# Gate banks, update bank and the order of a gated linear recurrence

## The chip, the cores and the metric

One NeuronCore of one Trainium2 chip runs the whole program. It has five engines, each with its own in-order queue: PE (TensorE, matrix products into PSUM), DVE (VectorE), ACT (ScalarE), POOL (GpSimd) and SP (SyncE, which issues DMAs here). They run side by side and meet at semaphores: an instruction adds to one when it ends, and a wait holds its engine's queue until a count is reached. The metric is the time of one execution on the device in microseconds (us).

## The reference

The program is one layer of a diffusion backbone: 2048 tokens of width 1024, a prefix of 256 context tokens, one layer. A modulated norm and an input projection feed two groups of channels, a convolution module and a two-directional gated recurrence (HGRN2, 4 heads of 128 channels). Their outputs go through one output projection; then each of 16 experts takes its top 256 tokens. The change concerns the recurrence:

```python
def forget_gate(f_logits, lb):
    f = lb + (1.0 - lb) * jax.nn.sigmoid(f_logits)
    return split_heads(jnp.log(f)), split_heads(1.0 - f)

def step(state, xs):                       # one chunk of tokens
    qc, kc, vc, gc = xs                    # kc = 1 - f, gc = log f
    b = jnp.cumsum(gc, axis=2)
    b_last = b[:, :, -1:, :]
    k_dec = kc * jnp.exp(b_last - b)
    new_state = jnp.exp(b_last)[..., 0, :, None] * state + einsum('bhck,bhcv->bhkv', k_dec, vc)
    o_inter = einsum('bhtk,bhkv->bhtv', qc * jnp.exp(b), state)
    scores = einsum('bhtk,bhsk,bhtsk->bhts', qc, kc, decay)   # decay = exp(b_t - b_s), s <= t
    return new_state, o_inter + einsum('bhts,bhsv->bhtv', scores, vc)
```

It runs forward over the tokens and backward over the reversed tokens; the context prefix gives the start states. Each head's output is then normed by its mean square, scaled and multiplied by `silu(g)` (the readout).

## The kernel before, in words

The stages follow one another: modulation, input projection with the convolution module, the recurrence (`heads_stage`, L813), output projection, selection, experts. Only `heads_stage` is touched.

It takes the heads one after the other. A head has 10 units, written in `UNITS` (L818): units 0 and 1 are the context in the two directions (256 tokens, two tiles of 128, no output), units 2 to 9 are segments of 512 tokens (four tiles), forward and backward in turn. A unit passes through all engines, and every engine's queue is written by hand as a loop over iterations i = 0 to 9, in which the engine works on units i - 2 to i + 3 at once:

- PE `project` (L1463): the gate's logits of unit i + 3, 24 bf16 matmuls (three products of high and low halves, eight blocks of the width) into the one bank `pj`. Its first one waits for the weights' low half (`w_lo`) and for ACT's tanh of the unit before (`th_ok`), which empties the bank.
- ACT `gate` (L1110): G = tanh of half the logits. DVE `forget` (L1271): G = G * lh0 + lh1, which is f. ACT `logs` (L1118): E = Ln(G). POOL `keep` (L1047): KK = 1 - G.
- DVE `sums` (L1280): the running sum B of E (a scan), the values sm at block ends, and the differences. ACT `exps` (L1126): their exponentials into E, B and se.
- POOL `decay_k` (L1056): five products, first the diagonal blocks of KX, then KK, then three cross blocks of KX. DVE `decay_q` (L1308): E = q * E; `decay_q_start` (L1318): QI.
- PE `transposes` (L1476) of KK into `pk`, and ACT `turn` (L1143) to KT. PE `score` (L1485): 16 matmuls of 32 columns into `pat`. DVE `mask` (L1330): the scores under the triangle `msk` into AT.
- PE `update` (L1499): per tile KT x v into `pu`, two banks in turn. DVE `chain` (L1342): copies the last state to slot 0 of S (a memset for the context), then state after state through the tiles.
- PE `output` (L1515): four matmuls v x AT and four S x QI into `po`. DVE `collect` (L1358).
- The readout of the last four units of a head runs in iterations 9 to 12, which are 9 of the head and 0 to 2 of the next, with later steps up to iteration 4: ACT `squares`, PE `mean`, ACT `mean_log`, `inverse_root`, `half_tanh`, `cast`; POOL `normed`, `low`; DVE `gated`, `read`. The text calls an iteration that holds steps of it a readout iteration.

In PE's queue of iteration i (L1546) twelve projections of unit i + 3 alternate with four updates of unit i and eight outputs of unit i - 1; then come the mean and the transposes of unit i + 1, and the other twelve projections beside the first twelve scores of unit i + 1. The PSUM banks are all eight in use: `pu` 2, `po` 2, `pj`, `pk`, `pat`, `hpm`.

The weights of the next head are split into two bf16 halves by ACT (cast, L1108) and DVE (subtract, L1265) at the end of iterations 6 and 7; `project` of the next head's unit 0 stands in iteration 7, of unit 1 in iteration 8. Heads 1 and 2 share one loop body; 0 and 3 are written out.

Of the kernel before, what the change touches and what calls it, by code (L numbers as in the profile page):

```python
# [812 lines left out]
def heads_stage(nc, K, I, scr, GW_):  # L813
# [10 lines left out]
    CHAIN = sum((TC if s < 0 else SEG) // P + 1 for _, s in UNITS)  # L824
# [32 lines left out]
    def C(h, i):  # L857
        h, i = at(h, i)
        return h * CHAIN + sum(tiles(j) + 1 for j in range(i))

# [9 lines left out]
    with nc.cleanup_on_exit(), ExitStack() as ctx:  # L870
# [16 lines left out]
        S = m.sb("S", [P, 2, ST + 1, P])  # L887
        sm = m.sb("sm", [P, 2, ST, SMW])
        se = m.sb("se", [P, 2, ST, SMW])
        lh = m.sb("lh", [P, 2, 2])  # L890
        ngh = m.sb("ngh", [P, 1])
        segm = m.sb("segm", [P, SEG])
        msk = m.sb("msk", [P, 2, SEG])
        sqb = m.sb("sqb", [P, 2, SEG])
        rsb = m.sb("rsb", [P, 2, SEG])
# [5 lines left out]
        pu = [m.ps(f"pu{i}", [P, SEG]) for i in range(2)]  # L901
        po = [m.ps(f"po{i}", [P, SEG]) for i in range(2)]
        pj, pk, pat, pm = m.ps("pj", [P, SEG]), m.ps("pk", [P, SEG]), m.ps("pat", [P, SEG]), m.ps("hpm", [P, SEG])
# [6 lines left out]
        pj_ps, th_ok, f_ok, kk_ok, lf_ok, b_ok = (m.sem("pj_ps"), m.sem("hth_ok"), m.sem("f_ok"), m.sem("kk_ok"),  # L910
                                                  m.sem("lf_ok"), m.sem("b_ok"))
# [15 lines left out]
        lpm = [pm, pj, pm, pj]  # L927
# [37 lines left out]
        with nc.Block() as block:  # L965
# [67 lines left out]
            def _(pool):  # L1033
# [8 lines left out]
                for d, sign in ((0, 1), (1, -1)):  # L1042
                    mv = msk[:, d, :].rearrange("p (t j) -> p t j", j=P)
                    nc.gpsimd.affine_select(out=mv, in_=mv, compare_op=ALU.is_ge, fill=0.0, base=0,
                                            pattern=[[0, ST], [sign, P]], channel_multiplier=-sign).then_inc(msk_ok, 1)

                def keep(h, i):  # L1047
                    h, i = at(h, i)
                    p, n = i % 2, size(i)
                    wait(pool, f_ok, U(h, i) + 1)  # L1050
# [3 lines left out]
                    nc.gpsimd.tensor_scalar(KK[:, p, 0:n], G[:, p, 0:n], -1.0, 1.0, ALU.mult, ALU.add).then_inc(kk_ok, 1)  # L1054
# [20 lines left out]
                def normed(r, j):  # L1075
                    wait(pool, rs_ok, r * NSEG + j + 1)
                    nc.gpsimd.tensor_tensor(of[:, j], of[:, j], rsb[:, j % 2], ALU.mult).then_inc(y_ok, 1)
# [26 lines left out]
            def _(act):  # L1104
# [5 lines left out]
                def gate(h, i):  # L1110
# [5 lines left out]
                    nc.scalar.activation(G[:, p, 0:n], pj[:, 0:n], ACT.Tanh, scale=0.5).then_inc(th_ok, 1)  # L1116
# [1496 lines left out]
```

## Time and profile before

| | |
|---|---|
| median of 3 runs | 2402.62 us (2401.71 to 2403.46) |
| profiled execution | 2400.17 us, span 2398.5 us |
| PE busy | 2214.4 us, 92% of the span |
| DVE busy | 1577.6 us, 66% |
| ACT busy | 1037.6 us, 43% |
| POOL busy | 544.5 us, 23% |
| chain that ended last | PE 42%, DVE 1%, the experts' matmuls (L89 to L91) 27% of it |

The span is the time from the first to the last instruction of the profiled execution. Busy shares are averages over stages that differ much; the chain that ended last covers the experts at the end of the program and says nothing of the recurrence, which ends at 1015.2 us on PE. What the recurrence waits for is read from views of that stretch alone.

### The profile page before, as it was taken

The page shows a single profiled execution, that of the slowest core. Times are in us where ns is not written, and L with a number is a line of the kernel's source. Part 1 is how long each engine was busy: PE and PEld are TensorE (multiplying, and loading weights), DVE is VectorE, ACT ScalarE, POOL GpSimd, SP SyncE. Part 2 cuts the span into 40 slices and gives each one's busy share as a digit, 9 for nine tenths or more (in the row PEclk, how much of TensorE's full clock was granted, in tenths as well). Part 3 has the DMA queues.
Part 4 walks back from the last instruction along what each step waited for, and adds up shares of the span by engine and source line. Part 5 has one row for each costly group of instructions (what it writes and reads, how often), then busy time and mean ns, then how long its engine had stood idle before and what let it go on. Part 6 is the DMA issues. An engine that isn't in the chain of part 4 may idle for free. (4 is left out here: it accounts for less than half of the span.)

```text
span 2398.5 us, 38684 instructions
## 1 busy us (share of the span) xinstructions
PE 2214.4 (92%) x14739; PEld 1497.4 (62%) x14885; DVE 1577.6 (66%) x2275; ACT 1037.6 (43%) x1333; POOL 544.5 (23%) x567
## 2 busy tenths in 40 slices
PE   7799999998999898869985799999999999999995
PEld 3344444444878786735552777777777777777773
DVE  2749999784768776732336566666666666666666
ACT  3511011455565656534443344444444444444444
POOL 1610001013545455313333111110111010111111
PEclk9899999999999999989996899999999999999998
DMA  8431002543012110364433676767766666667776
GB/s 333 84 80 36 18 23 88 160 139 110 14 45 56 35 55 23 113 197 159 156 123 141 221 245 217 232 212 232 230 226 236 226 221 225 230 221 234 227 237 263
DMA packets 219907, 379.23 MB, mean 158 GB/s; under 512 B 42915, under 2 KB 80803, under 8 KB 219309
## 3 DMA queue, kind: packets, MB, share of 16 engines
q1 hardware_dynamic: 201678, 319.48, 39.7%
q0 software_dynamic: 16528, 56.47, 8.8%
q10 hardware_dynamic: 1616, 2.16, 0.3%
q8 instruction: 52, 0.85, 0.1%
q14 instruction: 33, 0.27, 0.0%
HBM read 314.49 MB, written 63.59 MB: 158 GB/s over the span
## 5 line engine op out<-in xcount | busy, mean ns | idle before, releaser
L89 PE MATMUL pgu<-xhi,mwhi 128*128 128x256 bf16 x2048 | 558.6, 273 | 0.0
L91 PE MATMUL pgu<-xhi,mwlo 128*128 128x256 bf16 x2048 | 558.5, 273 | 0.0
L90 PE MATMUL pgu<-xlo,mwhi 128*128 128x256 bf16 x2048 | 558.5, 273 | 0.0
L2351 DVE TENSOR_TENSOR mwlo<-mwst,mwhi 128x2048 bf16<-128x2048 f32 x187 | 426.8, 2282 | 0.0
L2248 ACT ACTIVATE mwhi<-mwst 128x2048 bf16<-128x2048 f32 x186 | 350.8, 1902 | 0.0
L2256 ACT ACTIVATE thb<-pgu 128x256 f32<-128x256 f32 x128 | 49.1, 384 | 547.7 <-PE pgu L91 547.7
L655 DVE SCALAR_TENSOR_TENSOR co<-u,taps,co 128x1984 f32<-128x1984 f32 (+22 forms) x120 | 234.1, 1951 | 3.7
L1472 PE MATMUL pj<-hhi,wst 128*128 128x512 bf16 (+1 forms) x606 | 209.9, 369 | 28.9 <-ACT G L1116 16.2
L2184 POOL TENSOR_TENSOR mpflag<-mpflag 1x1 f32<-1x1 f32 x46 | 37.5, 816 | 846.5 <-DVE ysb L2378 579.2
L2362 DVE SCALAR_TENSOR_TENSOR thb<-thb,pgu 128x256 f32<-128x256 f32 x128 | 53.8, 420 | 258.8 <-ACT thb L2256 258.8
L89 PEld LDWEIGHTS pgu<-xhi,mwhi 128*128 128x128 bf16 x2048 | 200.5, 98 | 24.6
L90 PEld LDWEIGHTS pgu<-xlo,mwhi 128*128 128x128 bf16 x2048 | 200.5, 98 | 24.5
L91 PEld LDWEIGHTS pgu<-xhi,mwlo 128*128 128x128 bf16 x2048 | 200.5, 98 | 23.3
L2521 PE MATMUL pd<-mwhi,flo 128*128 128x512 bf16 x511 | 193.7, 379 | 0.8
L2520 PE MATMUL pd<-mwlo,fhi 128*128 128x512 bf16 x497 | 188.4, 379 | 2.9 <-DVE flo L2370 1.4
L2519 PE MATMUL pd<-mwhi,fhi 128*128 128x512 bf16 x481 | 182.3, 379 | 4.2 <-DVE ysb L2378 4.1
L1494 PEld LDWEIGHTS pat<-E,KX 128*128 128x128 f32 x1024 | 151.2, 195 | 23.4 <-POOL KX L1070 8.5
L1494 PE MATMUL pat<-E,KX 128*128 128x32 f32 x1024 | 144.1, 251 | 12.7 <-POOL KX L1070 6.9
L1472 PEld LDWEIGHTS pj<-hhi,wst 128*128 128x128 bf16 x640 | 82.6, 129 | 52.5 <-issue 24.9
L1472 PE MATMUL pj<-hlo,wst 128*128 128x512 bf16 (+1 forms) x310 | 114.2, 369 | 0.9 <-ACT G L1116 0.9
L2378 DVE SCALAR_TENSOR_TENSOR ysb<-pd,gate,g 128x512 f32<-128x512 f32 x64 | 47.9, 748 | 84.5 <-PE pd L2521 84.5
L89 PE MATMUL pjob<-hhi,whi 128*128 128x512 bf16 x251 | 95.1, 379 | 0.3
(358 smaller groups left out, 4219.5 us busy)
## 6 DMA issues: line engine op xcount, KB each, us to landing
mwst<-in_w_gate SPq DMA_DIRECT2D x32, 2048.0 KB, 9.5
mwst<-in_w_up SPq DMA_DIRECT2D x32, 2048.0 KB, 8.1
mwst<-in_w_down SPq DMA_DIRECT2D x32, 2048.0 KB, 8.1
wst<-in_w_in SPq DMA_DIRECT2D x28, 512.0 KB, 6.2
big<-in_ada_w SPq DMA_DIRECT2D x5, 2048.0 KB, 17.9
s_rows<-row SPq DMA_DIRECT2D x16, 520.0 KB, 2.9
u<-in_ada_w SPq DMA_DIRECT2D x8, 1024.0 KB, 6.4
xt<-in_x SPq DMA_DIRECT2D x16, 512.0 KB, 4.4
```

The source lines that it names most:

```text
L89: nc.tensor.matmul(out, lh, rh, start=(first and k == 0), stop=False)
L90: nc.tensor.matmul(out, lh, rl, start=False, stop=False)
L91: ins = nc.tensor.matmul(out, ll, rh, start=False, stop=(last and k == n - 1))
L655: nc.vector.scalar_tensor_tensor(o, i, taps[:, c, k:k + 1], o, ALU.mult, ALU.add).then_inc(tap_ok, 1)
L1472: ins = nc.tensor.matmul(pj[:, 0:n], w, x, start=(mm == 0), stop=(mm == 3 * KD - 1))
L1494: ins = nc.tensor.matmul(pat[:, n * CH:(n + 1) * CH], KX[:, p, n * P:(n + 1) * P], E[:, p, n * CH:(n + 1) * CH], start=True, stop=True)
L2248: nc.scalar.activation(whi[:, b, ks], wst[:, b % NS, ks], ACT.Copy).then_inc(w_hi, 1)
L2351: nc.vector.tensor_tensor(wlo[:, b, ks], wst[:, b % NS, ks], whi[:, b, ks], ALU.subtract)\
L2362: nc.vector.scalar_tensor_tensor(thb[:, p], thb[:, p], 1.0, pgu[p][:, 0, :], ALU.add, ALU.mult)\
L2519: nc.tensor.matmul(pd[q % 2][:], fh, whi[:, 4 + c, k, :], start=(k == 0), stop=False)
L2520: nc.tensor.matmul(pd[q % 2][:], fh, wlo[:, 4 + c, k, :], start=False, stop=False)
L2521: last = nc.tensor.matmul(pd[q % 2][:], fl, whi[:, 4 + c, k, :], start=False, stop=(k == KD - 1))
```

## The change

In words, by engine:

- PSUM: `pu` becomes one bank and `pj` two. `project` of unit i now waits for the tanh of unit i - 2; `update` of unit i now waits until the whole chain of unit i - 1 is done.
- PE: in an iteration, four projections stand beside the updates, four beside the first four outputs, none beside the last four; the mean comes between the two halves of the outputs; sixteen projections stand beside the sixteen scores.
- Gate: `forget` is gone. `logs` takes lh0 and lh1 as scale and bias; `keep` computes (G - 1) * (-lh0), with -lh0 in a third column of lh.
- States: S holds four states for each of two units and two directions; the copy to slot 0 and the memset are gone, the first state of a context unit is a copy of `pu`.
- DVE's order in an iteration: mask, constants, decay_q, weight split, sums, chain, collect, decay_q_start, readout. Before: mask, decay_q, forget, collect, chain, sums, decay_q_start, readout, weight split, constants.
- ACT's weight split stands first in iterations 6 and 7. POOL's `normed` stands one iteration later and behind `keep`, and `rsb` has three buffers. The mask is 128 wide and read four times.

The core of the diff:

```diff
-        pu = [m.ps(f"pu{i}", [P, SEG]) for i in range(2)]
+        pu = m.ps("pu", [P, SEG])
+        pj = [m.ps(f"pj{i}", [P, SEG]) for i in range(2)]
...
-                    nc.gpsimd.tensor_scalar(KK[:, p, 0:n], G[:, p, 0:n], -1.0, 1.0, ALU.mult, ALU.add).then_inc(kk_ok, 1)
+                    nc.gpsimd.tensor_scalar(KK[:, p, 0:n], G[:, p, 0:n], -1.0, lh[:, d, 2:3], ALU.add, ALU.mult).then_inc(kk_ok, 1)
...
                         if there(i + 1, prev, cur, nxt):
                             decay_k(h, i + 1)
-                        for r, j in due(h, i, 10, prev, cur):
-                            normed(r, j)
                         if there(i + 2, prev, cur, nxt):
                             keep(h, i + 2)
+                        for r, j in due(h, i, 11, prev, cur):
+                            normed(r, j)
...
-                    wait(act, f_ok, U(h, i) + 1)
+                    wait(act, th_ok, U(h, i) + 1)
...
-                    nc.scalar.activation(E[:, p, 0:n], G[:, p, 0:n], ACT.Ln).then_inc(lf_ok, 1)
+                    nc.scalar.activation(E[:, p, 0:n], G[:, p, 0:n], ACT.Ln, bias=lh[:, d, 1:2], scale=lh[:, d, 0:1])\
+                        .then_inc(lf_ok, 1)
...
                     for i in range(NU):
+                        if nxt and i in (6, 7):
+                            split(h + 1, i - 6)
                         for r, j in due(h, i, 9, prev, cur):
...
                         if cur:
                             mask(h, i)
+                        if nxt and i in (7, 8):
+                            constants(h + 1, i - 7)
                         if there(i + 1, prev, cur, nxt):
                             decay_q(h, i + 1)
+                        if nxt and i in (6, 7):
+                            split(h + 1, i - 6)
                         if there(i + 2, prev, cur, nxt):
-                            forget(h, i + 2)
+                            sums(h, i + 2)
+                        if cur:
+                            chain(h, i)
                         if there(i - 2, prev, cur, nxt):
                             collect(h, i - 2)
-                        if cur:
-                            chain(h, i)
-                        if there(i + 2, prev, cur, nxt):
-                            sums(h, i + 2)
...
-                        wait(pe, th_ok, U(h, i))
+                        wait(pe, th_ok, U(h, i - 1))
...
-                        wait(pe, ch_ok, C(h, i - 1))
+                        wait(pe, ch_ok, C(h, i))
...
-                        for mm in range(12):
-                            if mm < ST:
-                                if cur:
-                                    update(h, i, mm)
-                            elif there(i - 1, prev, cur, nxt):
-                                output(h, i - 1, mm - ST)
+                        for mm in range(ST):
+                            if cur:
+                                update(h, i, mm)
                             if ahead:
                                 project(h, i + 3, mm)
-                        for r, j in due(h, i, 9, prev, cur):
-                            mean(r, j)
+                        for mm in range(2 * ST):
+                            if there(i - 1, prev, cur, nxt):
+                                output(h, i - 1, mm)
+                            if ahead and mm < ST:
+                                project(h, i + 3, ST + mm)
+                            if mm == ST - 1:
+                                for r, j in due(h, i, 9, prev, cur):
+                                    mean(r, j)
...
-                            if ahead and n < 12:
-                                project(h, i + 3, 12 + n)
+                            if ahead:
+                                project(h, i + 3, 2 * ST + n)
```

How the queues stand now. PE in a full iteration of the loop body, from the last outputs (po from QI and S) over the transposes (pk) to the first scores (pat), before:

```order
L1531 MATMUL po<-QI,S 128x128
L1472 MATMUL pj<-hhi,wst 128x512
L1531 MATMUL po<-QI,S 128x128
L1472 MATMUL pj<-hlo,wst 128x512
L1531 MATMUL po<-QI,S 128x128
L1472 MATMUL pj<-hhi,wst 128x512
L1482 MATMUL pk<-ident,KK 128x128 x4
L1472 MATMUL pj<-hhi,wst 128x512
```

The same place after:

```order
L1531 MATMUL po1<-AT,v 128x128
L1477 MATMUL pj1<-hhi,wst 128x512
L1531 MATMUL po1<-AT,v 128x128
L1477 MATMUL pj1<-hlo,wst 128x512
L1537 MATMUL po1<-QI,S 128x128 x4
L1487 MATMUL pk<-ident,KK 128x128 x4
L1477 MATMUL pj1<-hhi,wst 128x512
```

The four outputs from the states lost their projections, which stand beside the last scores instead.

DVE in a readout iteration, from the readout's last step (tg) over mask (AT) and decay_q (E) to the scan (B), before:

```order
L1376 SCALAR_TENSOR_TENSOR tg<-tg,gT 128x512
L1339 MEMSET hflag 1x1
L1340 COPY_PREDICATED AT<-msk,pat 128x512
L75 REGISTER_ALU
L1315 TENSOR_TENSOR E<-qT,E 128x512
L75 REGISTER_ALU
L1277 TENSOR_SCALAR G<-G,lh 128x512
L1366 COPY oT<-po0 128x512
L75 REGISTER_ALU
L1350 COPY S<-S 128x128
```

and after:

```order
L1385 SCALAR_TENSOR_TENSOR tg<-tg,gT 128x512
L1346 MEMSET hflag 1x1
L1348 COPY_PREDICATED AT<-msk,pat 128x512
L75 REGISTER_ALU
L1322 TENSOR_TENSOR E<-qT,E 128x512
L75 REGISTER_ALU
L1294 SCALAR_TENSOR_TENSOR B<-segm,E 128x512
```

Forget, collect (oT), the copy of S and the chain no longer stand between decay_q and the scan; collect and chain follow it.

ACT at the weight split of iteration 6 (wst from wst), behind the exponentials (se) before:

```order
L1141 ACTIVATE se<-sm 128x60
L75 ISA x2
L1108 ACTIVATE wst<-wst 128x1024
L75 REGISTER_ALU
L1116 ACTIVATE G<-pj 128x512
```

and after, ahead of the logarithm (E from G and lh):

```order
L1126 ACTIVATE G<-pj0 128x512
L75 ISA x2
L1118 ACTIVATE wst<-wst 128x1024
L1136 ACT_TABLE_LOAD
L1136 ACTIVATE E<-G,lh 128x512
```

The cast moved from the end of the iteration to its beginning.

## Rows read from the trace of the kernel before

**Rows 1.** Windows, recurrence by head: busy us (count) per engine, granted clock, DMA share.

```profile
573.20:676.80 103.60, 96.59 (x707) 83.25 (x719) 68.47 (x174) 58.96 (x84) 49.03 (x64) 0.97 0.07 20
676.80:789.50 112.70, 101.57 (x730) 86.43 (x741) 86.05 (x185) 66.78 (x101) 60.29 (x72) 0.97 0.18 49
789.50:903.90 114.40, 103.22 (x731) 87.88 (x742) 85.83 (x185) 66.88 (x102) 60.33 (x72) 0.96 0.17 47
903.90:1015.20 111.30, 98.03 (x675) 84.85 (x683) 82.37 (x175) 66.63 (x97) 56.25 (x66) 0.95 0.22 71
```

**Rows 2.** Groups of instructions by line, PE, 554:1022: busy, mean, idle before, releasers.

```profile
L1472 PE MATMUL pj<-hhi,wst 128*128 128x512 bf16 (+1 forms) x606 | 209.9, 369 | 28.9 <-ACT G L1116 16.2 <-DVE wst L1265 8.0 <-PEq L406 4.2
L1494 PE MATMUL pat<-E,KX 128*128 128x32 f32 x1024 | 144.1, 251 | 12.7 <-POOL KX L1070 6.9 <-issue 4.9
...
L1510 PE MATMUL pu<-v,KT 128*128 128x128 f32 x288 | 60.2, 300 | 3.0 <-ACT G L1116 2.2 <-ACT KT L1148 0.5
...
L1482 PE MATMUL pk<-ident,KK 128*128 128x128 f32 x144 | 22.4, 273 | 1.9 <-POOL KK L1066 1.9
```

**Rows 3.** Timeline of PE: start us, us, engine, line, operation, tiles, count, idle before.

```profile
863.43 0.38 PE L1526 MATMUL po<-AT,v 128*128 128x128 f32 x2
...
863.86 0.38 PE L1526 MATMUL po<-AT,v 128*128 128x128 f32 x2
...
868.92 0.30 PE L1494 MATMUL pat<-E,KX 128*128 128x32 f32 x2
...
869.28 0.30 PE L1494 MATMUL pat<-E,KX 128*128 128x32 f32 x2
...
989.76 1.06 PE L1531 MATMUL po<-QI,S 128*128 128x128 f32 x8
990.66 0.60 PE L1482 MATMUL pk<-ident,KK 128*128 128x128 f32 x4
991.10 3.72 PE L1494 MATMUL pat<-E,KX 128*128 128x32 f32 x32
994.65 1.14 PE L1510 MATMUL pu<-v,KT 128*128 128x128 f32 x8
```

**Rows 4.** Windows, one iteration each: undisturbed, with readout, with the weight wait.

```profile
624.90:635.80 10.90, 10.80 (x84) 10.08 (x85) 7.35 (x19) 5.79 (x8) 5.39 (x8) 1.00 0.09 26
823.60:836.30 12.70, 11.35 (x85) 10.10 (x86) 10.94 (x20) 7.28 (x12) 8.18 (x10) 1.00 0.10 21
881.10:894.90 13.80, 11.52 (x87) 10.74 (x86) 8.18 (x21) 6.46 (x12) 7.13 (x9) 0.75 0.14 38
```

**Rows 5.** Timeline of PE, after the weight wait.

```profile
883.86 0.39 PE L1472 MATMUL pj<-hhi,wst 128*128 128x256 bf16 x1 [2.28 <-DVE wst L1265]
```

**Rows 6.** Timeline of DVE, the readout iteration.

```profile
836.58 0.83 DVE L1376 SCALAR_TENSOR_TENSOR tg<-tg,gT 128x512 f32<-128x512 f32 x1 [1.48 <-ACT tg L1171]
...
837.97 2.98 DVE L1315 TENSOR_TENSOR E<-qT,E 128x512 f32<-128x512 f32 x1
840.87 1.27 DVE L1277 TENSOR_SCALAR G<-G,lh 128x512 f32<-128x512 f32 x1
...
844.52 2.20 DVE L1287 TENSOR_TENSOR_SCAN B<-segm,E 128x512 f32<-128x512 f32 x1
```

**Rows 7.** Lines L1277 and L1315 (forget, decay_q): count, ns min/median/max.

```profile
L1277 DVE TENSOR_SCALAR G<-G,lh x40: 392/842/1483, 563.6 to 989.4; 128x512 f32<-128x512 f32 x32, 128x256 f32<-128x256 f32 x8
...
L1315 DVE TENSOR_TENSOR E<-qT,E x32: 693/910/2976, 582.9 to 996.3; 128x512 f32<-128x512 f32 x32
```

**Rows 8.** Timeline of POOL, same iteration.

```profile
839.13 1.26 POOL L1063 TENSOR_TENSOR KX<-KK,B 128x512 f32<-128x512 f32 x1
...
841.82 1.96 POOL L1070 TENSOR_TENSOR KX<-KX,se 128x128 f32<-128x128 f32 x3
```

**Rows 9.** Timeline of ACT, same iteration.

```profile
837.05 1.28 ACT L1124 ACT_TABLE_LOAD   x1
...
847.77 0.63 ACT L1132 ACTIVATE E<-B 128x512 f32<-128x512 f32 x1 [3.11 <-DVE B L1297]
```

More of the change, by code:

```diff
@@ L823, in heads_stage @@
     SMW = 15
-    CHAIN = sum((TC if s < 0 else SEG) // P + 1 for _, s in UNITS)
+    CHAIN = sum((TC if s < 0 else SEG) // P for _, s in UNITS)
     READ = [2, 1, 3, 0]
@@ L858, in C, with state, start @@
         h, i = at(h, i)
-        return h * CHAIN + sum(tiles(j) + 1 for j in range(i))
+        return h * CHAIN + sum(tiles(j) for j in range(i))
+    def state(i, n):
+        return i % 2, i // 2 % 2, n
+    def start(i, n):
+        return state(i, n - 1) if n else state(i - 2, tiles(i - 2) - 1)
     def cross(d):
@@ L1158, in mean_log @@
                     wait(act, ms_ps, r * NSEG + j + 1)
-                    if j >= 2:
-                        wait(act, y_ok, r * NSEG + j - 1)
-                    nc.scalar.activation(rsb[:, j % 2], pm[:], ACT.Ln, bias=K["eps"][:, 0:1]).then_inc(ln_ok, 1)
+                    if j >= 3:
+                        wait(act, y_ok, r * NSEG + j - 2)
+                    nc.scalar.activation(rsb[:, j % 3], pm[:], ACT.Ln, bias=K["eps"][:, 0:1]).then_inc(ln_ok, 1)
                 def inverse_root(r, j):
                     wait(act, ln_ok, r * NSEG + j + 1)
-                    nc.scalar.activation(rsb[:, j % 2], rsb[:, j % 2], ACT.Exp, scale=-0.5).then_inc(rs_ok, 1)
+                    nc.scalar.activation(rsb[:, j % 3], rsb[:, j % 3], ACT.Exp, scale=-0.5).then_inc(rs_ok, 1)
                 def half_tanh(r, j):
@@ L1202, in one @@
                             cast(r, j)
-                        if nxt and i in (6, 7):
-                            split(h + 1, i - 6)
                         for r, j in due(h, i, 10, prev, cur):
@@ L1353, in chain @@
                     for n, t in enumerate(order(i)):
-                        wait(dve, ch_ok, done + n)
-                        nc.vector.scalar_tensor_tensor(S[:, d, n + 1, :], S[:, d, n, :], se[:, p, t, 8:9],
-                                                       pu[p][:, t * P:(t + 1) * P], ALU.mult, ALU.add).then_inc(ch_ok, 1)
+                        d, b, k = state(i, n)
+                        rows = pu[:, t * P:(t + 1) * P]
+                        wait(dve, ch_ok, C(h, i) + n)
+                        if UNITS[i][1] < 0 and n == 0:
+                            nc.vector.tensor_copy(S[:, d, b, k, :], rows).then_inc(ch_ok, 1)
+                        else:
+                            _, b0, k0 = start(i, n)
+                            nc.vector.scalar_tensor_tensor(S[:, d, b, k, :], S[:, d, b0, k0, :], se[:, p, t, 8:9], rows,
+                                                           ALU.mult, ALU.add).then_inc(ch_ok, 1)
                 def collect(h, i):
@@ L1390, in _ @@
                     constants(0, d)
-                forget(0, 0)
                 wait(dve, msk_ok, 2)
                 sums(0, 0)
-                forget(0, 1)
                 sums(0, 1)
@@ L1416, in one @@
                             gated(r, j)
-                        if nxt and i in (6, 7):
-                            split(h + 1, i - 6)
-                        if nxt and i in (7, 8):
-                            constants(h + 1, i - 7)
                         if not nxt and i == 8:
@@ L1530, in output @@
                         t = order(i)[n]
[L1531 removed]
+                        _, b, k = start(i, n)
+                        ins = nc.tensor.matmul(po[p][:, t * P:(t + 1) * P], S[:, d, b, k, :], QI[:, p, t * P:(t + 1) * P],
                                                start=False, stop=(n == ST - 1), skip_group_check=True)
```

63 lines of the change are left out of this document (28 added, 35 removed).

## The prediction

> **What bounds the kernel now.** The page puts PE at 92% busy, so I read first where PE is not working, then what its work costs. The recurrence (line 813 on) fills 573.2 to 1015.2 us, one stretch per head: 103.6, 112.7, 114.4 and 111.3 us, 442.0 in all, with DVE busy about 80 us and ACT about 65 of each [rows 1]. PE's groups of instructions by line tell the rest: before the projections (L1472) it sat idle 28.9 us, of which 16.2 waited for ACT's tanh of the single gate bank, 8.0 for DVE's split of the next head's weights, and 4.2 is the start of the stage, which stays; the updates between them (L1510) waited another 2.2 us for the same tanh. So 26.4 us hang on gate bank and weights (16.2 + 8.0 + 2.2). Before the scores (L1494) and transposes (L1482) PE waited 12.7 + 1.9 = 14.6 us, mostly for POOL's KX [rows 2].
>
> The timeline of PE prices the work. A bf16 projection beside an fp32 output repeats every 0.43 us; beside a score every 0.36. Bare, 4 outputs (two passes each, x8) take 0.90 us, so 0.225 each, and 16 scores 3.55, so 0.22 each [rows 3]. A projection thus costs its full 0.21 beside an output and less beside a score, where PE has few columns to move.
>
> Three iterations show three regimes [rows 4]. An undisturbed one takes 10.9 us at clock 1.00 with PE busy throughout. A full one with the previous head's readout takes 12.7 with PE busy 11.35 and DVE 10.94. In the third, 13.8 us, PE stood 2.28 us for the weight split [rows 5], and the granted clock of the stretch is 0.75: after the wait PE runs at the lower of its two levels (1.2 instead of 2.4 GHz) for a while. Over the four heads the clock is 0.97, 0.97, 0.96, 0.95 [rows 1]; (1 - clock) times length is 3.1 + 3.4 + 4.6 + 5.6 = 16.7 us of full-speed work lost, some of it while PE had nothing to do. I count 15.
>
> **The change part by part.**
>
> Two gate banks, and a wait on the tanh of two units back: project(i+3) no longer waits for gate(i+2). That tanh is two iterations old when asked for, so the wait is gone, not moved. The weight split goes to the front of iterations 6 and 7 on ACT and ahead of `sums` on DVE; ACT's cast and DVE's subtract then run while PE does a whole iteration before the projection that needs them. Together -26.4. What is late next on PE is the scores' inputs, below.
>
> Sixteen projections beside scores: 4 per iteration leave the outputs, where one adds 0.43 - 0.225 = 0.21 us, for the bare scores, where one adds 0.36 - 0.22 = 0.13. That is 0.08 x 4 = 0.32 us in each iteration with both scores and a projection ahead: 8 in each of the first three heads, 6 in the last, 30 x 0.32 = -9.7. Bounds: 0 (if the four outputs that are now bare cost 0.30 each) and -25 (if a projection beside a score cost nothing: 0.21 x 4 x 30).
>
> DVE loses `forget` (0.84 us in the median, 1.27 in the readout iteration shown) and the copy of S at the head of each chain, and `sums` moves ahead of `chain` [rows 6, 7]. Now scores wait for POOL's KX, which waits for ACT's exponentials, which wait 3.11 us for DVE's differences [rows 6, 8, 9]. In the readout iteration shown, `decay_q` ends at 840.95 (837.97 + 2.98), but the scan starts only at 844.52, behind forget, collect, copy and chain. ACT's Ln no longer needs forget: table load at 837.05 plus 1.28 plus 0.63 puts it at 839.0, so the scan can start at 841.0, 3.6 us sooner, and the exponential moves from 847.77 towards 844.2. POOL's `normed` now stands behind `decay_k` and `keep`, so POOL's 4.65 us from KX to the last cross product (839.13 to 843.78) begin when the exponentials are there, not behind the readout. PE was idle 1.35 us of that iteration (12.7 - 11.35, [rows 4]), the gate's wait among it; 3.6 us less of latency covers that with over 2 to spare. Of the 14.6 I count 9.6 gone. 5 stay, in the iterations behind the two-tile context units, where PE has little to put over the same 4.65 us. Bounds: all gone (14.6), or none.
>
> The folded gate adds a per-partition scale and bias to Ln and one to POOL's `keep`; both stand off PE's path. One more tiny DVE instruction per constant and the smaller mask are under 0.2 us beside a waiting DVE. No price.
>
> The clock: idle stretches of 2.3 us go. I count 10 of the 15; 5 stay with the context waits and the tail. Bounds 0 and 15.
>
> What is added is the wait of update(i) for chain(i-1), since there is one bank for state updates. In PE's queue the output, the transposes and the scores stand behind it. chain(i-1) stands on DVE behind mask, decay_q and sums(i+1). DVE's work in a readout iteration was 10.94 us [rows 4]; without forget it is about 9.6, against 10.6 of PE (10.9 - 0.32), so the chain is done before PE comes back. But DVE also waits 1.48 us for ACT's half tanh [rows 6], which stays, and 9.6 + 1.5 is just above 10.6. For the 12 readout iterations (four in each of the last three heads) I add 0.5 us each, 6 in all, between 0 and 2.3 each.
>
> On DVE the row shows `decay_q` taking 0.69 us at best and 2.98 at worst; during the worst one, 837.97 to 840.95, POOL's KX ran whole from 839.13 to 840.39 [rows 6 to 8]. The Trainium skill (SBUF — State Buffer, "Who interferes with whom") says a DVE instruction with two SBUF inputs and a GpSimd instruction that reads SBUF block each other for one whole instruction, whoever starts first. That speaks against moving the scan, also of two SBUF inputs, into POOL's busiest stretch. By the rule the scan would lose one POOL instruction, 1.3 us, and the added wait could reach 12 x 1.3 = 16 us. The row shows more than one lost, 2.29 us (2.98 - 0.69), which makes 28; the trace does not bear out "one", and the 28 is the bound I keep.
>
> Sum: 26.4 + 9.7 + 9.6 + 10 - 6 = 49.7 us. The profiled execution took 2400.2 us (span 2398.5 and 1.7 around it), so 2350.5; the median of the runs shown, 2402.6, is 2.4 above that execution, and I add the same: 2353 us. The rivals' times below have the 2.4 in them too.
>
> **The rivals.**
>
> POOL's ring takes over (gate waits become KX waits). For it: every long wait on the scores today names KX, and POOL's five instructions still come in a row. Against: in the undisturbed iteration POOL is busy 5.39 of 10.9 us and PE never waits. If each of the 24 iterations 1 to 6 of the four heads keeps 1 us, the gain is 24 smaller: 2377.
>
> PE alone sets the pace. Nothing of the waits or the low clock is left: 26.4 + 14.6 + 15 + 9.7 = 65.7, so 2337. For it: the undisturbed iterations exist already. Against: the context units' short cover.
>
> The waits only move. With in-order queues all 26.4 and 14.6 us could reappear on DVE's and ACT's later work, and with them the clock; only the 9.7 us of pairing stay: 2393. Against: DVE is free a quarter and ACT two fifths of a later head's stretch [rows 1].
>
> The one bank decides (slower). Each update waits for the chain behind DVE's queue. Place: start of each iteration. Price: readout iterations 10.94 - 1.27 + 1.48 + 2.29 (the scan blocked as decay_q was) = 13.4 us; the other 20 full ones 7.35 - 0.84 (forget in the median) + 2 x 2.29 = 11.1; the 8 short ones as now, (442 - 12 x 12.7 - 20 x 10.9) / 8 = 9.0. Together 161 + 222 + 72 = 455 against 442, so 2415. It decides once DVE's period averages more than 442 / 40 = 11.05 us. Against: this asks every scan to be blocked at its worst.
>
> **How the numbers follow.** Forecast 0.65, KX ring 0.19, PE alone 0.08, waits only move 0.04, one bank 0.04. What a measurement can tell from no change is 0.2%, some 5 us; only the worst of "waits only move" falls inside it (0.02). So faster 0.94, same 0.02, slower 0.04. The range reaches from 2339, close to PE alone, to 2379, the KX ring with it; beyond lie the last two rivals, half of PE alone and the worse tail of the ring, under 0.2.
>
> **What would show it.** Right: the four heads' stretches near 95 to 101 us instead of 103.6 to 114.4; PE's idle time before the projections down to a few us, with no row naming ACT's G or DVE's weights; clock 0.98 or more there; full iterations near 10.6. The KX ring shows as idle time before the scores naming KX or E. The one bank shows as idle time before the update naming DVE's S. The forecast is wrong if full iterations stay above 11.5, or if PE's time falls in the stretch but the stages behind it begin no sooner.

## The result and the profile after

The changed kernel takes 2378.53 us (median of 4 runs, 2374.49 to 2381.93), the kernel before 2402.16 in the same comparison: ratio 0.9902, 95% interval 0.9884 to 0.9919. It is 23.6 us faster. The forecast said 49 us faster (2353): the sign and the range held, but less than half of the gain came.

The whole run is a blunt measure here. Behind the recurrence all kernels of this study have the same code, and the profiled executions still differ there (1383.3 to 1388.3 us from the end of the recurrence to the end of the span). So I use the length of the recurrence itself: on PE, from the first projection to the end of the last state product. Before it is 456.5 us (558.7 to 1015.2), after 428.8 (561.3 to 990.1): 27.7 us gained.

The heads' stretches after, in windows (columns as in [rows 1], which they answer):

```profile
574.80:673.10 98.30, 93.13 (x707) 81.18 (x719) 64.96 (x156) 61.63 (x85) 52.91 (x66) 0.98 0.08 24
673.10:780.00 106.90, 98.58 (x730) 85.41 (x740) 84.61 (x167) 69.68 (x100) 66.88 (x73) 0.97 0.19 52
780.00:886.10 106.10, 97.56 (x730) 84.24 (x741) 84.45 (x167) 69.67 (x100) 65.84 (x73) 0.98 0.18 51
886.10:990.10 104.00, 94.09 (x675) 82.27 (x684) 80.22 (x157) 68.51 (x95) 58.84 (x65) 0.97 0.23 76
```

The first head, which has no readout of another beside it, is where the forecast put it (95 to 101). The three with readout are 6 to 9 us longer than it. PE's groups by line say what it waits for, answering [rows 2]:

```profile
L1477 PE MATMUL pj<-hhi,wst 128*128 128x512 bf16 (+1 forms) x609 | 207.6, 366 | 4.4 <-PEq L406 4.2
L1499 PE MATMUL pat<-E,KX 128*128 128x32 f32 x1024 | 154.5, 243 | 19.4 <-DVE E L1322 11.1 <-POOL KX L1080 5.3 <-issue 1.7
...
L1515 PE MATMUL pu<-v,KT 128*128 128x128 f32 x288 | 56.8, 288 | 4.8 <-DVE S L1364 2.0 <-issue 1.7 <-ACT KT L1161 0.5
...
L1487 PE MATMUL pk<-ident,KK 128*128 128x128 f32 x144 | 22.4, 273 | 1.3 <-POOL KK L1076 1.3
L1545 PE MATMUL hpm<-sqb,mean_p 128*128 128x512 f32 x26 | 13.6, 604 | 4.1 <-ACT sqb L1168 4.1
```

The 26.4 us before projections and updates are gone: 4.4 is left, the start of the stage. New are 11.1 before the scores for DVE's E (`decay_q`), 4.1 before the means for ACT's squares and 2.0 before the updates for the one bank's chain. All three lead back to DVE. The squares (695.55 in head 1) stand in ACT's queue behind `cast`, and that waited for DVE's `read`:

```profile
694.02 0.63 ACT L1189 ACTIVATE hmh<-of 128x512 bf16<-128x512 f32 x1 [1.91 <-DVE of L1395]
```

Before scores and transposes together PE waits 19.4 + 1.3 = 20.7 us, where the kernel before had 14.6 and the forecast 5. Single iterations, answering [rows 4] (a readout iteration twice, then an undisturbed one):

```profile
704.51:722.01 17.50, 13.69 (x82) 12.23 (x85) 14.81 (x21) 9.43 (x15) 12.87 (x14) 0.80 0.08 16
811.43:827.67 16.24, 12.42 (x83) 11.16 (x85) 14.29 (x20) 8.72 (x14) 11.80 (x13) 0.89 0.08 16
604.27:614.88 10.61, 10.51 (x86) 9.89 (x86) 6.03 (x16) 5.98 (x8) 6.71 (x8) 1.00 0.00 1
```

The undisturbed one is 10.61, as forecast (10.93 less 0.32). The two others are iteration 3 of heads 1 and 2. PE waits 3.71 us for `decay_q` in each (the two largest of the four waits in the 11.1), then runs at the lower of its two levels for a while (granted clock 0.80 and 0.89), longer in one than in the other: the same wait costs 6.9 or 5.6 us above an undisturbed iteration. Each recurrence below is that of one execution, so a difference of a few us between two of them can be one such stretch of low clock.

DVE's timeline of two readout iterations, answering [rows 6] (start us, us, line, tiles, idle before):

```profile
802.13 1.11 DVE L1385 SCALAR_TENSOR_TENSOR tg<-tg,gT 128x512 f32<-128x512 f32 x1 [1.30 <-ACT tg L1184]
...
803.80 0.69 DVE L1322 TENSOR_TENSOR E<-qT,E 128x512 f32<-128x512 f32 x1
805.26 3.37 DVE L1294 TENSOR_TENSOR_SCAN B<-segm,E 128x512 f32<-128x512 f32 x1 [0.78 <-ACT E L1136]
...
809.88 1.49 DVE L1364 SCALAR_TENSOR_TENSOR S<-S,se,pu 128x128 f32<-128x128 f32 x4
811.29 1.66 DVE L1334 TENSOR_TENSOR QI<-E,se 128x512 f32<-128x512 f32 x1
812.87 1.54 DVE L1395 SCALAR_TENSOR_TENSOR of<-of,ngh,tg 128x512 f32<-128x512 f32 x1
815.63 0.97 DVE L1385 SCALAR_TENSOR_TENSOR tg<-tg,gT 128x512 f32<-128x512 f32 x1 [1.22 <-ACT tg L1184]
...
817.15 3.05 DVE L1322 TENSOR_TENSOR E<-qT,E 128x512 f32<-128x512 f32 x1
```

And POOL's beside it, answering [rows 8]:

```profile
804.52 0.68 POOL L1064 TENSOR_SCALAR KK<-G,lh 128x512 f32<-128x512 f32 x1
805.17 1.26 POOL L1087 TENSOR_TENSOR of<-of,rsb 128x512 f32<-128x512 f32 x1
806.40 1.15 POOL L1092 TENSOR_TENSOR hml<-of,hmh 128x512 bf16<-128x512 f32 x1
811.13 1.27 POOL L1073 TENSOR_TENSOR KX<-KK,B 128x512 f32<-128x512 f32 x1 [3.59 <-ACT B L1147]
...
817.29 1.25 POOL L1087 TENSOR_TENSOR of<-of,rsb 128x512 f32<-128x512 f32 x1
818.51 1.14 POOL L1092 TENSOR_TENSOR hml<-of,hmh 128x512 bf16<-128x512 f32 x1
```

Four DVE instructions with two SBUF inputs take over twice their own time while POOL works: the scan 3.37 us (1.22 alone, below) beside `normed` and `low`, QI 1.66 (0.68 alone) and `read` 1.54 (0.74) beside KX and KK, and in the next round `decay_q` 3.05 (0.69). I call the time above its own the time that an instruction is held. From `gated` to `gated` DVE needs 13.50 us, then 12.77, against the 10.61 of PE in an undisturbed iteration. In a readout iteration DVE is now the bound.

### The profile page after: what moved, and what is told of

It is laid out like the page before. It is cut to its first block and busy times, and to the rows that moved or that the text cites. A ratio compares the mean times of both kernels' runs of the same rounds, so it can differ in the third digit from the quotient of the medians.

```text
span 2377.9 us, 38614 instructions
## 1 busy us (share of the span) xinstructions
PE 2207.4 (93%) x14739; PEld 1489.7 (63%) x14885; DVE 1569.0 (66%) x2203; ACT 1047.8 (44%) x1333; POOL 561.7 (24%) x567
## 3 DMA queue, kind: packets, MB, share of 16 engines
q10 hardware_dynamic: 1616, 2.16, 0.3%
## 5 line engine op out<-in xcount | busy, mean ns | idle before, releaser
L91 PE MATMUL pgu<-xhi,mwlo 128*128 128x256 bf16 x2048 | 558.7, 273 | 0.0
L1499 PEld LDWEIGHTS pat<-E,KX 128*128 128x128 f32 x1024 | 165.9, 198 | 34.1 <-issue 13.8
L1499 PE MATMUL pat<-E,KX 128*128 128x32 f32 x1024 | 154.5, 243 | 19.4 <-DVE E L1322 11.1
L1477 PEld LDWEIGHTS pj<-hhi,wst 128*128 128x128 bf16 x640 | 90.4, 141 | 18.3 <-issue 4.7
L1294 DVE TENSOR_TENSOR_SCAN B<-segm,E 128x512 f32<-128x512 f32 (+1 forms) x40 | 58.1, 1451 | 59.0 <-ACT E L1136 59.0
```

Of the source, the lines that this page charges most:

```text
L91: ins = nc.tensor.matmul(out, ll, rh, start=False, stop=(last and k == n - 1))
L1294: nc.vector.tensor_tensor_scan(B[:, p, way], segm[:, 0:n], E[:, p, way], 0.0, ALU.mult, ALU.add)\
L1477: ins = nc.tensor.matmul(pj[i % 2][:, 0:n], w, x, start=(mm == 0), stop=(mm == 3 * KD - 1))
L1499: ins = nc.tensor.matmul(pat[:, n * CH:(n + 1) * CH], KX[:, p, n * P:(n + 1) * P], E[:, p, n * CH:(n + 1) * CH], start=True, stop=True)
```

## The experiments

"Recurrence" is the length defined above, of the profiled execution. Each ratio is to the kernel before on the same chip, with its 95% interval.

| kernel | median us | ratio | recurrence us |
|---|---|---|---|
| before | 2402.16 | 1 | 456.5 |
| changed | 2378.53 | 0.9902 (0.9884 to 0.9919) | 428.8 |
| e1: `normed`, `low` on 16 columns | 2352.74 | 0.9790 (0.9774 to 0.9807) | 405.8 |
| e2: cast last | 2371.65 | 0.9869 (0.9853 to 0.9885) | 424.1 |
| e3: DVE's old order | 2358.80 | 0.9817 (0.9800 to 0.9833) | 408.5 |
| e4: old pairing | 2382.33 | 0.9911 (0.9894 to 0.9927) | 433.8 |
| e5: `normed` at its old place | 2387.34 | 0.9917 (0.9900 to 0.9934) | 437.9 |
| e6: chain ahead of sums | 2360.60 | 0.9807 (0.9789 to 0.9826) | 412.0 |
| e7: before, with the new banks | 2399.41 | 0.9975 (0.9963 to 0.9986) | 453.1 |
| e8: e3 and cast last | 2360.05 | 0.9803 (0.9784 to 0.9822) | 411.2 |
| e9: `normed` behind the scan | 2371.37 | 0.9854 (0.9838 to 0.9871) | 421.0 |
| e10: e3 and `normed` behind the scan | 2359.91 | 0.9815 (0.9797 to 0.9833) | 413.5 |
| e11: e3, old weight split | 2359.73 | 0.9804 (0.9788 to 0.9821) | 413.5 |
| e12: e3, old pairing | 2359.77 | 0.9809 (0.9790 to 0.9827) | 415.2 |
| e13: e3, `normed` at its old place | 2387.13 | 0.9926 (0.9902 to 0.9949) | 438.2 |
| e14: e7, `normed` at its new place | 2380.55 | 0.9890 (0.9860 to 0.9919) | 436.2 |
| e15: e3, old banks | 2370.43 | 0.9860 (0.9836 to 0.9884) | 421.9 |

**What DVE loses, and to what (e1 to e3, e6, e9).**

e1:

```diff
-  nc.gpsimd.tensor_tensor(of[:, j], of[:, j], rsb[:, j % 3], ALU.mult)
+  nc.gpsimd.tensor_tensor(of[:, j, 0:16], of[:, j, 0:16], rsb[:, j % 3, 0:16], ALU.mult)
-  nc.gpsimd.tensor_tensor(ml[:, j % 2], of[:, j], mh[:, j % 2], ALU.subtract)
+  nc.gpsimd.tensor_tensor(ml[:, j % 2, 0:16], of[:, j, 0:16], mh[:, j % 2, 0:16], ALU.subtract)
...
```

Not shown is a memset of `ml` at the start of the stage.

> The changed kernel with POOL's normed and low reduced to 16 of their 512 columns (the readout's norm and low half are left out for the rest); all waits and places stay. Theory P (POOL's back-to-back keep, normed and low hold DVE's scan and decay_q): the scan of iterations 1 to 3 falls from up to 3.4 us to 1.5 or less, iterations 2 and 3 of heads 1 to 3 fall from 12.5 and 16.6 us to 10.6 to 11.5, the heads' stretches from 106.9, 106.1, 104.0 to about 98, 98, 96, and the kernel loses some 20 to 25 us. Theory R (a ring of queues: ACT's cast waits for DVE's read and holds half tanh, gate and logs behind it): nothing in the order of the queues changes, the stretches stay above 103 and the kernel is at most 8 us faster than the changed one.

The recurrence lost 23.0 us (428.8 to 405.8), iterations 2 and 3 of heads 1 and 2 became 10.19 and 11.33. DVE's `decay_q` and scan there:

```profile
803.65 0.72 DVE L1325 TENSOR_TENSOR E<-qT,E 128x512 f32<-128x512 f32 x1
804.72 1.23 DVE L1297 TENSOR_TENSOR_SCAN B<-segm,E 128x512 f32<-128x512 f32 x1 [0.34 <-ACT E L1139]
```

As theory P said, and with DVE's order unchanged. PE's 2.0 us of waiting for the chain before the updates are gone too. The two POOL instructions also got shorter for POOL itself, but POOL waits for ACT's B anyway, 126.4 us of this stretch in e1 and 3.59 us in the changed kernel's round above, so its own length was not the point.

e2 moves two lines of ACT's loop: `cast` goes behind `half_tanh` and `gate`.

> The changed kernel with ACT's cast behind half tanh and gate instead of ahead of them. Theory R: cast's wait of 1.9 to 2.3 us for read no longer holds half tanh, gate and the next logs; gated on DVE comes at once, iterations 2 and 3 fall to 10.6 to 11.5 us, heads 1 to 3 to about 98 to 100, the kernel is 15 to 25 us faster than the changed one. Theory P: DVE's own blocked scan and decay_q set its period, only the 1.2 us of gated's wait can go, and at most 6 us are gained.

4.7 us of the recurrence, P's "at most 6". DVE's wait for the half tanh fell from 17.7 to 6.4 us in all, but the scan's busy time grew from 57.4 to 67.0.

e3:

```diff
-  if there(i + 2, prev, cur, nxt):
-      sums(h, i + 2)
-  if cur:
-      chain(h, i)
   if there(i - 2, prev, cur, nxt):
       collect(h, i - 2)
+  if cur:
+      chain(h, i)
+  if there(i + 2, prev, cur, nxt):
+      sums(h, i + 2)
```

> The changed kernel with DVE's order of before: collect and chain ahead of sums. Theory P: the scan comes behind POOL's run and is not blocked (1.3 us or less), but KX comes later; heads 1 to 3 go either way by less than 3 us each. Rival B (the one bank for state updates, chain behind sums in DVE's queue, holds PE's updates): with chain ahead of sums PE's idle time before the updates goes from 2 us to 0 and heads 1 to 3 fall by 3 us or more each. The forecast's own step on sums ahead of chain says the opposite of B: PE's idle time before the scores grows by up to 9.6 us over the stage.

This is the answer: 20.3 us of the recurrence for the order of three steps in one queue. P's "less than 3 us a head" was far too small, since it looked at the scan alone. B's two figures came true, but the updates' wait is 2.0 us of the 20.3, and in e1 it went without a change of order. The forecast's step has the wrong sign: before scores and transposes PE now waits 14.0 + 2.4 us, not more than the 20.7 of the changed kernel.

```profile
L1499 PE MATMUL pat<-E,KX 128*128 128x32 f32 x1024 | 152.0, 240 | 14.0 <-POOL KX L1080 7.9 <-issue 4.6
...
L1487 PE MATMUL pk<-ident,KK 128*128 128x128 f32 x144 | 22.4, 274 | 2.4 <-POOL KK L1076 2.4
```

DVE's timeline there, same iteration of the head as above, and POOL's:

```profile
794.88 0.84 DVE L1322 TENSOR_TENSOR E<-qT,E 128x512 f32<-128x512 f32 x1
795.65 1.48 DVE L1364 SCALAR_TENSOR_TENSOR S<-S,se,pu 128x128 f32<-128x128 f32 x4
797.05 1.26 DVE L1294 TENSOR_TENSOR_SCAN B<-segm,E 128x512 f32<-128x512 f32 x1
798.35 1.06 DVE L1301 COPY sm<-B 128x16 f32<-128x16 f32 x1
...
801.29 0.68 DVE L1334 TENSOR_TENSOR QI<-E,se 128x512 f32<-128x512 f32 x1
801.89 0.74 DVE L1395 SCALAR_TENSOR_TENSOR of<-of,ngh,tg 128x512 f32<-128x512 f32 x1
804.11 1.37 DVE L1385 SCALAR_TENSOR_TENSOR tg<-tg,gT 128x512 f32<-128x512 f32 x1 [1.47 <-ACT tg L1184]
```

```profile
793.74 2.68 POOL L1080 TENSOR_TENSOR KX<-KX,se 128x128 f32<-128x128 f32 x3
...
796.55 0.68 POOL L1064 TENSOR_SCALAR KK<-G,lh 128x512 f32<-128x512 f32 x1
797.21 2.16 POOL L1087 TENSOR_TENSOR of<-of,rsb 128x512 f32<-128x512 f32 x1
...
802.53 1.27 POOL L1073 TENSOR_TENSOR KX<-KK,B 128x512 f32<-128x512 f32 x1 [2.03 <-ACT B L1147]
```

The chain's four instructions (1.48 us here, 1.49 in the changed kernel) read `pu` in PSUM and are not held. Ahead of the scan they stand beside POOL's cross products and `keep`, and behind the differences come only QI and `read`, which are all but done when POOL's next KX begins (802.53). In the changed kernel the chain stands between the differences and QI: the scan falls on `normed` and `low`, QI and `read` on KX.

e6 swaps `chain` and `sums` alone and leaves `collect` last.

> The changed kernel with DVE's chain ahead of sums; collect stays behind both. If what counts is the time at which the scan starts (theory P: 1.5 us later puts it where POOL's run lets it through), this is as good as chain and collect ahead of sums: scan and decay_q 1.5 us or less in iterations 2 and 3, and 15 to 20 us faster than the changed kernel. If collect behind sums is the cause (ACT's squares wait for it and PE's mean for those, 1.4 us of idle time in iteration 2), it stays within 6 us of the changed kernel.

16.8 of the 20.3 us: the chain's place decides, not collect's. The mean in iteration 2 of each later head still waits 0.7 to 0.8 us for ACT's squares, but not because of collect: in head 1 that had ended at 690.42, and the squares began at 694.38, behind `cast` and its wait of 1.35 us for `read`.

e9:

```diff
   for r, j in due(h, i, 11, prev, cur):
+      wait(pool, b_ok, 3 * U(h, i + 2) + 1)
       normed(r, j)
```

> The changed kernel, DVE's order unchanged, with one wait more: POOL's normed (and low behind it) starts only when DVE's scan of unit i + 2 is done. Theory P (the overlap of normed and low with scan and decay_q is the loss, not the place of the scan in DVE's queue): decay_q falls from 3.05 to 1.0 or less and the scan from 3.37 to 1.5 or less in iterations 2 and 3, POOL's two instructions fit in its 3.6 us of waiting for the exponentials, and the kernel is 14 to 22 us faster than the changed one. Rival Q (chain, collect and the readout stand too late behind the scan, which waits 55 us in all for ACT's Ln): the order is the same, so at most 6 us are gained.

Between the two: 7.8 us of the recurrence. The scan and `decay_q` came free (1.22 and 0.69), but now the differences and a small subtraction are held:

```profile
801.03 1.22 DVE L1295 TENSOR_TENSOR_SCAN B<-segm,E 128x512 f32<-128x512 f32 x1 [0.78 <-ACT E L1137]
...
802.58 1.66 DVE L1305 TENSOR_TENSOR B<-B,sm 128x512 f32<-128x512 f32 x1
804.16 1.13 DVE L1307 TENSOR_TENSOR sm<-sm 128x16 f32<-128x16 f32 x1
```

For the first full round of head 2 in four kernels (from the `gated` of 802.13 in the changed one), I add up how long each instruction is held; its own time is the shortest one seen (0.69 `gated`, `decay_q` and differences, 0.18 sm copy, 0.17 small subtraction, 0.68 QI, 0.74 `read`, 1.22 scan):

| | held | gated to gated | difference |
|---|---|---|---|
| changed | 4.35 | 13.50 | 9.15 |
| e9 | 3.17 | 12.32 | 9.15 |
| e1 | 2.28 | 11.42 | 9.14 |
| e3 | 2.73 | 11.29 | 8.56 |

In the three kernels with one order this round is the held time plus the same 9.15 us, within 0.01: what POOL holds is what the round grows by, and moving POOL's two instructions about only changes which DVE instruction pays. It is not always so exact. In the next round the differences of the changed kernel, e9 and e1 are 8.37, 8.85 and 8.81 (held 4.41, 3.02 and 2.10): up to 0.5 us of being held there takes the place of a wait. e3 is also without the 0.78 us that the scan waits for ACT's Ln in the other order.

**Whether the old order leaves anything (e8, e10).** Both take e3 and add the edit of e2 or of e9.

> The changed kernel with DVE's order of before and ACT's cast behind half tanh and gate. DVE still waits 22.8 us for ACT's half tanh in the kernel with DVE's old order alone. Theory: that wait shrinks to 6 us or less, the readout iterations go from 11.1 towards 10.8, and it is 3 to 6 us faster than that kernel (2353 to 2356). Rival: PE is already the bound in those iterations, and the time stays within 2 us of 2359.

> The kernel with DVE's order of before (collect and chain ahead of sums), and the same wait of POOL's normed for the scan. There the scan already runs mostly beside no long POOL instruction (1.26 us); theory P expects 0 to 4 us from what is still held (sm copy 1.06, differences 1.53): 2355 to 2359. If normed comes too late for read and cast, it is 2 to 6 us slower than with DVE's old order alone.

Neither helps: 411.2 and 413.5 against 408.5. In e8 DVE's wait for the half tanh fell only from 22.8 to 17.9 us, the small copy into sm was held longer (2.99 us at 797.41, where e3 has 1.06), and the readout iterations were up to 11.33 (11.23 in e3). That its recurrence is 2.7 us longer is chance: at the end of the last head PE waits the same time before the scores in both, and in e8 the scores then take 2.56 us more, at the lower clock (granted clock 0.50 from 960 to 965 us, in e3 0.73 from 959 to 964). e3's row, then e8's:

```profile
957.97 3.95 PE L1499 MATMUL pat<-E,KX 128*128 128x32 f32 x32 [1.13 <-issue]
```

```profile
957.21 6.51 PE L1499 MATMUL pat<-E,KX 128*128 128x32 f32 x32 [1.14 <-issue]
```

e10 is slower, as its second expectation allowed. No run made e3 better without leaving work out; by the whole times e6, e8 and e10 to e12 (ratios 0.9803 to 0.9815) can't be told from it.

**What the parts are worth (e4, e5, e7, e11 to e15).** e4 and e12 put PE's twelve and twelve projections back, e4 into the changed kernel, e12 into e3.

> The changed kernel with PE's order of before (twelve projections beside updates and all eight outputs, twelve beside scores). The forecast's term of 0.32 us in each of 30 iterations: undisturbed iterations go from 10.61 back to 10.93, the kernel is about 9.7 us slower than the changed one. Rival (the readout iterations are set by DVE, so pairing is worth nothing there): only some 18 undisturbed iterations lose 0.32, 6 us, and iterations 1 to 3 of heads 1 to 3 keep their lengths.

> The kernel with DVE's order of before, and PE's order of before (twelve projections beside updates and outputs). With PE the bound again, 30 iterations lose 0.32 us: 9 to 10 us slower than with DVE's old order alone, 2368 to 2369. Rival: in readout iterations PE still waits for KX, and the twelve of them lose nothing; then 18 x 0.32 = 5.8 us, 2364 to 2365.

The undisturbed iterations are 10.93 in both, so the 0.32 is real. Iterations 3 to 5 of heads 1 and 2 keep their lengths in e12 (11.16 as in e3), since DVE sets them; iteration 1 grows by 0.69. The recurrence grows by 5.0 and 6.7 us, but 4.1 of the 6.7 lie in the last two iterations of the last head, behind the wait shown above for e3 and e8 (here the scores take 6.09 us). So the rivals' 6 is near the upper end of what it is worth; the whole times (0.9911, 0.9809) do not resolve it.

e11 puts the weight split of ACT and DVE back to the end of iterations 6 and 7.

> The kernel with DVE's order of before, and the weight split back at the end of iterations 6 and 7 on ACT and DVE. The forecast's term: PE's 8.0 us of waiting for the weights comes back in iterations 7 and 8 of the first three heads, with 3 x 1 to 2 us of low clock behind it: 9 to 14 us slower than with DVE's old order alone, 2368 to 2373. Rival: the two gate banks have given the split an iteration more, and less than 4 us come back.

PE waits three times 1.5 us for the weights, where the kernel before waited six times and 8.0 us: the rival, in part. The recurrence grows by 5.0; the whole time (0.9804) shows nothing.

e7 takes the kernel before and exchanges the banks and their waits, nothing else.

> The kernel before with the PSUM banks alone exchanged (two for the gate, one for state updates, with their waits); order, forget, copies, pairing and weight split as before. The forecast's term: of the 26.4 us of idle time before projections and updates, the 18.4 that wait for tanh go and the 8.0 that wait for the weights stay, with 3 to 6 us of low clock: 20 to 25 us faster than before, 2378 to 2383. Rival (waits only move): the tanh's wait comes back before scores or updates (the one bank's chain), under 8 us are gained, 2395 or more.

Only 3.4 us of the recurrence (0.25% of the time): the rival. The wait for the tanh is gone, and most of its time stands before the transposes and scores instead (12.6 us more there, 18.7 less before projections and updates):

```profile
L1473 PE MATMUL pj<-hhi,wst 128*128 128x512 bf16 (+1 forms) x606 | 210.0, 369 | 12.2 <-DVE wst L1266 7.8 <-PEq L406 4.2
L1495 PE MATMUL pat<-E,KX 128*128 128x32 f32 x1024 | 147.2, 254 | 15.9 <-POOL KX L1071 9.9 <-issue 5.2
...
L1483 PE MATMUL pk<-ident,KK 128*128 128x128 f32 x144 | 23.1, 279 | 11.3 <-POOL KK L1067 11.2
```

e5 and e13 move POOL's `normed` one iteration earlier and ahead of `keep`, as before: e5 in the changed kernel, e13 in e3.

> The changed kernel with POOL's normed back in its old place: one iteration earlier and ahead of keep. Theory P (what holds DVE is POOL's whole unbroken run of decay_k, keep, normed, low, whatever its order, beside the early scan): the run keeps its length, the scan or decay_q of iterations 2 and 3 still takes 2.5 us or more, heads 1 to 3 stay above 103 us, less than 6 us are gained. Rival N (the move of normed alone made the loss): heads 1 to 3 fall to 98 to 100 us and the kernel is 18 us or more faster than the changed one.

> The kernel with DVE's order of before, and POOL's normed back one iteration earlier and ahead of keep. Theory M (the wait that the gate banks free goes to POOL's KK and KX unless normed stands behind keep): PE's idle time before transposes grows by 8 us or more, and the recurrence (408.5 us from its first projection to its last state product) takes 425 or more. Rival: with chain ahead of sums the place of normed is worth under 5 us.

e5 is 9.1 us of the recurrence slower, so rival N's gain did not come; and the scan is still held, though it takes 2.28 us at most and not the 2.5 that P named. On PE what shows is a wait of 16.7 us for KK before the transposes: in head 1 iteration 1 goes from 10.39 to 16.94, while iteration 2 falls from 12.53 to 9.69. So what the place of `normed` alone costs DVE this run does not separate. e13 is 29.7 us slower than e3: theory M, and more than it said. POOL's row and PE's in e13:

```profile
789.07 1.27 POOL L1087 TENSOR_TENSOR of<-of,rsb 128x512 f32<-128x512 f32 x1 [8.50 <-ACT rsb L1178]
...
790.92 1.12 POOL L1064 TENSOR_SCALAR KK<-G,lh 128x512 f32<-128x512 f32 x1
```

```profile
L1487 PE MATMUL pk<-ident,KK 128*128 128x128 f32 x144 | 23.0, 277 | 14.8 <-POOL KK L1076 14.8
```

`normed` waits 8.50 us at the head of POOL's queue for ACT's inverse root, and `keep`, whose tanh had ended at 780.92, and the next unit's five products stand behind.

e14 adds `normed`'s new place to e7; e15 takes the banks out of e3.

> The kernel before with the PSUM banks exchanged and normed behind keep one iteration later (three buffers for rsb); forget, copies, DVE's order, pairing and weight split as before. Theory M: these two parts together free most of what the banks alone did not (3.4 us of the recurrence's 456.5): 440 us or less, 15 us faster than before in all. Rival L (DVE's work sets the readout iterations, 12.1 us from gated to gated with forget in it): the readout iterations stay at 11.8 or more, and 448 or more remain.

> The kernel with DVE's order of before, and the PSUM banks as before (one for the gate, two for state updates). If the gate's wait is the term that the forecast made it (16.2 + 2.2 us, and the low clock behind it), the recurrence grows from 408.5 to 427 to 433 us. If the other parts hide the wait for the tanh anyway, it stays below 415.

e14: 436.2, theory M (though the readout iterations take 11.8 us, where rival L put them). `normed`'s place is worth 16.9 us on top of the banks' 3.4. e15: 13.4 us, less than the 18 to 24 expected; the waits for the tanh themselves come back in full (24.7 us, 18.4 in the kernel before):

```profile
L1477 PE MATMUL pj<-hhi,wst 128*128 128x512 bf16 (+1 forms) x609 | 204.7, 362 | 25.5 <-ACT G L1126 21.1 <-PEq L406 4.2
...
L1515 PE MATMUL pu<-v,KT 128*128 128x128 f32 x288 | 57.1, 288 | 4.2 <-ACT G L1126 3.6 <-ACT KT L1161 0.5
```

but the scores' wait falls to 4.1 in exchange (14.0 in e3), the transposes' to 0.4 (2.4).

## Why the prediction was wrong, and where it was right

**The step that failed** is the place of DVE's `sums` ahead of `chain`. The forecast counted it as a gain (9.6 of the 14.6 us before the scores, because the scan could start 3.6 us sooner) and gave DVE's new load 6 us (9.6 us of work in a readout iteration and 1.5 of waiting, so 11.1 against 10.6). With the old order those figures were right: DVE works 9.64 us in a round of 11.29 in e3. In the changed kernel it is 11.33 in 13.50, because the scan, QI and `read` moved to where POOL reads. Together the step cost 20.3 us (e3 against the changed kernel). The 9.6 us did not come in either order: of the 14.6 us before scores and transposes, 20.7 stand in the changed kernel and 16.4 in e3; only e15, where the gate's waits stay, has 4.5. Without the step the gain in the recurrence is 48.0 us, where 49.7 were forecast, but that is luck: term by term, below, the sum does not hold. The windows, the changed kernel's round first, then e3's:

```profile
802.13:815.63 13.50, 11.40 (x82) 10.03 (x85) 11.33 (x19) 8.63 (x14) 9.84 (x11) 1.00 0.09 19
```

```profile
792.82:804.11 11.29, 10.62 (x76) 8.69 (x76) 9.64 (x19) 8.41 (x14) 9.18 (x10) 1.00 0.11 23
```

The material for it was in the forecast: `decay_q` at 2.98 us beside KX [rows 6 to 8], a bound of 28 us, and a rival with a round of 13.4 us (the scan blocked as `decay_q` was). Two things it passed over: the scan itself takes 2.20 us in its own row [rows 6], 0.98 above its shortest, and ahead of KX POOL ran `low`, so that `decay_q` was held through two POOL instructions:

```profile
838.02 1.14 POOL L1082 TENSOR_TENSOR hml<-of,hmh 128x512 bf16<-128x512 f32 x1
```

It took 6 because it looked for room in DVE's busy time and let the other end stand as a bound, though the new order shows the scan moving towards POOL's run.

**The first term, 26.4 us of gate and weight waits**, was right as waits and wrong as time. All of them went. But the banks alone bring 3.4 us (e7): their time reappears before the transposes and scores, as the rival "the waits only move" said. What turned them into time is POOL's `normed` behind `keep`, which the forecast mentioned for KX and did not price by itself: 16.9 us on top of the banks (e14), 29.7 when taken out of e3 (e13). The parts do not add up: the banks are worth 3.4 us put into the kernel before and 13.4 taken out of e3, `normed` 16.9 and 29.7. Taken out of e3 one by one, banks, `normed`, pairing (6.7) and split (5.0) cost 54.8 of a gain of 48.0, with e12's 4.1 of low clock among them. What the folded gate and the dropped copy bring by themselves was not tried.

**Pairing, 9.7:** the 0.32 us per iteration is what came (10.93 to 10.61), the count was not right. The readout iterations are not PE's, so 5.0 in e4 and at most 6.7 in e12. And the 0.32 is in part luck: 0.36 - 0.22 is 0.14 and not the 0.13 of the sum, and its rows give (0.43 - 0.225) - (0.36 - 0.222) = 0.067 us a projection, 0.27 an iteration and 8 us in all.

**The clock, 10:** (1 - clock) times length over the heads is 2.0 + 3.2 + 2.1 + 3.1 = 10.4 us after, against 16.7: 6.3. With DVE's old order the granted clock of heads 1 and 2 is 1.00, and 12.8 came. By this rough measure 6.5 of the 20.3 us that the order cost are low clock behind PE's waits.

**The rivals:** 2377, the time of "POOL's ring takes over", is nearest to the measured one, but by chance: KX is named for 5.3 us, not 24. "The one bank decides" had the right round for DVE and the wrong door: PE waits 11.1 us for `decay_q` and 2.0 for the bank, and only readout iterations pay, not the other 20 full ones.

**How DVE and POOL hold each other.** The Trainium skill (SBUF — State Buffer, "Who interferes with whom") states that a DVE instruction with two SBUF inputs contends with a GpSimd (POOL) instruction that reads SBUF. The rows agree: the scan takes 3.37 us against 1.22, `normed` in e3 2.16 against 1.26, and e1 shows what it is worth here. That the loser waits for one whole instruction, as the prediction has it, does not hold: the scan at 805.26 ended 1.08 us after `low` did, and `decay_q` at 817.15 ended 0.55 us after `low`, so each waited through `normed` and `low`.

The faster version is e3: 2358.80 us, 0.9817 (0.9800 to 0.9833) of the kernel before, its interval clear of the changed kernel's.

## What to carry to other kernels

When a wait goes, ask which queue stands behind the next one: exchanged banks were worth 3 us alone, and 20 once a POOL instruction that waited at the head of its queue was put behind work that was ready. When a step moves on DVE, lay the new order beside POOL's timeline and add the held time at its worst, instruction by instruction; instructions that read PSUM make good fillers beside POOL's run. And price the parts of a change once together and once each alone; in a ring they do not add.

## What the runs showed of the hardware that was not expected

- A DVE copy with one SBUF input and 16 elements per partition, into sm, takes 0.18 us alone, 1.06 us in e3 at 798.35, where POOL's `normed` ran from 797.21 to 799.37, and 2.99 in e8 at 797.41, where `keep`, `normed` and `low` ran from 797.34 to 800.37; so not only two-input instructions wait.
- POOL is held too: `normed` took 2.16 us in e3 against 1.26, beside the scan that began at 797.05. Why that scan got in, 0.18 us before `keep` ended, and `decay_q` at 817.15 in the changed kernel, 0.16 us before, did not, no run here tells.
- ACT's Ln of 128x512 with scale and bias from SBUF columns takes 0.81 us, with neither 0.63 (medians of 40); ACT had room for it.
